# Head norms of a two-layer hybrid trunk: plain float32 sums of squares against rounded high and low parts, with logarithms and exponentials in pairs

### Which function is being tuned?

```python
def l2_norm(x):
    xf = x.astype(jnp.float32)
    return xf * lax.rsqrt(jnp.sum(xf * xf, axis=-1, keepdims=True) + EPS)
...
    for layer in range(DEPTH):                      # DEPTH = 2
        ... = split_columns(h @ w_in[layer])        # x: 256 tokens x 2048
        qkv_a = jax.nn.silu(causal_depthwise_conv(qkv_a, conv_a_w[layer]))
        q_a, k_a, v_a = (t.reshape(bsz, seq, GDN_HEADS, GDN_HEAD_DIM) for t in jnp.split(qkv_a, 3, axis=-1))
        ...
        o_a = gated_delta_rule(l2_norm(q_a), l2_norm(k_a), v_a, g, beta)   # 8 heads of 128
```

### What does the change do?

Each square is written twice: in float32 (nsq) and rounded to fp32r (nhi). VectorE takes their difference (nlo). TensorE sums nhi and nlo by two fp32r products into the same bank, instead of one float32 product. Odd norms use another pair of banks than even ones. Logarithms and exponentials are issued for two norms at a time. The sums stand at k-tiles 2, 6, 13 and 15 of the group instead of 2, 6, 10 and 14, and prep_k waits for all norms ahead of its first product instead of its second.

```diff
--- before.py
+++ after.py
@@ -240,6 +240,9 @@
         zsc = sb("zsc", 98, [CT, T])
         ztc = sb("ztc", 118, [4, T])
         nsq = [sb("nsq0", 195, [4, T]), sb("nsq1", 199, [4, T])]
+        nlo = [sb("nlo0", 195, [4, T], F32R), sb("nlo1", 199, [4, T], F32R)]
+        nhi = [sb("nhi0", 154, [4, T], F32R), sb("nhi1", 158, [4, T], F32R)]
+        ones_r = sb("ones_r", 84, [P], F32R)
 
         kn = sb("kn", 187, [2, T])
         vs = sb("vs", 191, [2, T])
@@ -351,6 +354,9 @@
             if len(ap.shape) == 2:
                 return ap.rearrange("p (g u s) -> p g u s", u=2, s=w)[:, :, upper, :]
             return ap.rearrange("p m (g u s) -> p m g u s", u=2, s=w)[:, :, :, upper, :]
+
+        def norm_ps(n):
+            return ps[:, 4:6, :] if n % 2 else ps[:, 6:8, :]
 
         block = ctx.enter_context(nc.Block())
 
@@ -725,14 +731,17 @@
                     if n >= 2:
                         act.wait_ge(sem("normed"), 4 * layer + n - 1)
                     at = 4 * NORM[n]
-                    A.activation(nsq[n % 2][:], qkv[:, at:at + 4], ACT.Square).then_inc(sem("nsq_ready"), 1)
-
-                def norm_rs(n):
-                    act.wait_ge(sem("norm_ss"), 4 * layer + n + 1)
-                    A.activation(nsq[n % 2][:], ps[:, 6:8, :].rearrange("p b (c t) -> p (b c) t", t=T), ACT.Ln,
-                                 bias=epsb[:, 1:2])
+                    A.activation(nsq[n % 2][:], qkv[:, at:at + 4], ACT.Square)
+                    A.activation(nhi[n % 2][:], qkv[:, at:at + 4], ACT.Square).then_inc(sem("nsq_ready"), 1)
+
+                def norm_rs(*ns):
+                    for n in ns:
+                        act.wait_ge(sem("norm_ss"), 4 * layer + n + 1)
+                        A.activation(nsq[n % 2][:], norm_ps(n).rearrange("p b (c t) -> p (b c) t", t=T), ACT.Ln,
+                                     bias=epsb[:, 1:2])
                     A.drain()
-                    A.activation(nsq[n % 2][:], nsq[n % 2][:], ACT.Exp, scale=-0.5).then_inc(sem("nrs_ready"), 1)
+                    for n in ns:
+                        A.activation(nsq[n % 2][:], nsq[n % 2][:], ACT.Exp, scale=-0.5).then_inc(sem("nrs_ready"), 1)
 
                 def yc_high(half):
                     act.wait_ge(sem("yc_ready"), 2 * layer + half + 1)
@@ -760,20 +769,18 @@
                         tanh_half(ctan[:], cacc[:]).then_inc(sem("conv_a_tanh"), 1)
                     else:
                         norm_sq(0)
-                        norm_sq(1)
                         rounds(hc, 1)
                         attend_out(1)
-                        norm_rs(0)
+                        norm_sq(1)
                         rounds(hc + 1, 2, 1)
+                        norm_rs(0, 1)
+                        rounds(hc + 3, 2, 3)
                         norm_sq(2)
-                        norm_rs(1)
-                        rounds(hc + 3, 2, 3)
                         yc_high(0)
                         norm_sq(3)
-                        norm_rs(2)
-                        rounds(hc + 5, 2, 1)
-                        norm_rs(3)
-                        rounds(hc + 7, 1, 3)
+                        rounds(hc + 5, 1, 1)
+                        norm_rs(2, 3)
+                        rounds(hc + 6, 2, 2)
                     hc += 2 * RING
                     if 1 <= n <= 6 and n != 5:
 
@@ -1154,17 +1161,21 @@
 
                 def norm_sums(n):
 
-                    pe.wait_ge(sem("nsq_ready"), 4 * layer + n + 1)
-                    if n:
-                        pe.wait_ge(sem("nrs_ready"), 4 * layer + n)
+                    pe.wait_ge(sem("nsq_split"), 4 * layer + n + 1)
+                    if n == 1:
+                        pe.wait_ge(sem("oc_ready"), 2 * L1)
+                    if n >= 2:
+                        pe.wait_ge(sem("nrs_ready"), 4 * layer + n - 1)
                     for b in range(2):
-                        mm = M.matmul(pb[2 + b], ones, nsq[n % 2][:, 2 * b:2 * b + 2].rearrange("p c t -> p (c t)"),
-                                      start=True, stop=True)
+                        for part in (nhi, nlo):
+                            mm = M.matmul(norm_ps(n)[:, b], ones_r[:],
+                                          part[n % 2][:, 2 * b:2 * b + 2].rearrange("p c t -> p (c t)"),
+                                          start=part is nhi, stop=part is nlo)
                     mm.then_inc(sem("norm_ss"), 1)
 
                 inside = {0: {1: [turn_misc, qk_sums], 4: [lambda: index_scores(0)]}, 2: {4: [lambda: turn_probs(0)]},
                           6: {10: [lambda: turn_probs(1)]},
-                          7: {4 * m + 2: [lambda m=m: norm_sums(m)] for m in range(4)}}
+                          7: {at: [lambda m=m: norm_sums(m)] for m, at in enumerate((2, 6, 13, 15))}}
                 for n in range(8):
                     if n not in (0, 2, 6):
                         steps[n % 4](n // 4)
@@ -1192,10 +1203,10 @@
                     def prep_k():
 
                         pe.wait_ge(sem("prep_in"), n1)
+                        pe.wait_ge(sem("nrs_ready"), 4 * L1)
                         block4(pb[0], lambda o, a, t, m: M.matmul(o, gb[:, m], c_("tri"), start=True, stop=True)
                                ).then_inc(sem("prep_rows"), 1)
 
-                        pe.wait_ge(sem("nrs_ready"), 4 * L1)
                         pe.wait_ge(sem("prep_wT"), n1)
                         block4(pb[3], lambda o, a, t, m: M.transpose(o, vs[:, a, t], ident))
                         block4(pb[2], lambda o, a, t, m: M.transpose(o, kn[:, a, t], ident)
@@ -1384,6 +1395,7 @@
             def pairv(pair):
                 return ps[:, 2 * pair:2 * pair + 2, :].rearrange("p b (c t) -> p (b c) t", t=T)
 
+            V.memset(ones_r[:].bitcast(F32), 1.0)
             V.memset(epsb[:, 0:1], EPS)
             V.memset(epsb[:, 1:2], 4 * EPS)
             V.memset(epsb[:, 2:3], P * EPS)
@@ -1875,6 +1887,12 @@
                     V.tensor_reduce(lss[:, 0], ub[:].rearrange("p c t -> p t c"), AX.X, ALU.add
                                     ).then_inc(sem("ln_tiles"), 1)
 
+                def norm_low(*ms):
+                    for m in ms:
+                        dve.wait_ge(sem("nsq_ready"), 4 * layer + m + 1)
+                        V.tensor_tensor(nlo[m % 2][:], nsq[m % 2][:], nhi[m % 2][:].bitcast(F32), ALU.subtract
+                                        ).then_inc(sem("nsq_split"), 1)
+
                 def norm_qk(*ms):
                     for m in ms:
                         part = slice(4 * NORM[m], 4 * NORM[m] + 4)
@@ -1882,15 +1900,19 @@
                         V.scalar_tensor_tensor(qkv[:, part], qkv[:, part], P ** -0.5 if NORM[m] < 2 else 1.0,
                                                nsq[m % 2][:], ALU.mult, ALU.mult).then_inc(sem("normed"), 1)
 
+                norm_low(0)
                 z_silu(0, 0, zsc)
                 dve.wait_ge(sem("masks_landed"), 16)
                 dve.wait_ge(sem("oc_ready"), 2 * L1)
                 V.scalar_tensor_tensor(oc[:, 0:4], oc[:, 0:4], 0.5, zsc[:, 0:4], ALU.mult, ALU.mult)
                 done("yc_ready")
+                norm_low(1)
                 norm_qk(0, 1)
                 V.drain()
                 prep_inputs(0)
+                norm_low(2)
                 split_yc(0)
+                norm_low(3)
                 norm_qk(2, 3)
                 V.drain()
                 z_silu(1, 1, zsc)
```

### What did one profiled run look like?

How to read it: one execution, slowest core, us unless ns; L and a number is a source line. 1 busy time by engine, 2 the same in 40 slices (tenths; PEclk the granted TensorE clock), 3 DMA queues, 4 the chain that set the end, 5 groups by cost and what they waited for, 6 DMA issues and landing times.

```text
span 2202.8 us, 37773 instructions
## 1 busy us (share of the span) xinstructions
PE 2141.9 (97%) x14842; PEld 1950.5 (89%) x14842; DVE 1226.9 (56%) x2153; ACT 959.8 (44%) x1056; POOL 1664.1 (76%) x676
## 2 busy tenths in 40 slices
PE   5899999999999999999989999999999999999999
PEld 3799999988889988788989999999788999888899
DVE  6959874857555454535562894656667445430110
ACT  3344444483333534444344444446533354444442
POOL 1568768766765898988868885877767679898876
PEclk8899999999999999999999999999999999999999
DMA  9976535444443699898965664554445358966654
GB/s 374 400 254 230 179 125 182 163 134 161 160 156 113 226 340 332 303 339 321 360 236 182 195 212 144 164 165 151 158 144 162 129 182 318 340 205 204 228 184 153
DMA packets 122202, 479.58 MB, mean 218 GB/s; under 512 B 13360, under 2 KB 17712, under 8 KB 109392
## 3 DMA queue, kind: packets, MB, share of 16 engines
q1 hardware_dynamic: 121904, 477.54, 62.1%
q10 hardware_dynamic: 160, 0.13, 0.0%
HBM read 471.19 MB, written 6.29 MB: 217 GB/s over the span
## 4 chain that ended last, share of the span: by engine, by line
PE 42%; POOL 30%; issue 23%; DVE 3%; ACT 1%; DVEq 1%; POOLq 0%; ACTq 0%; DMA 0%
POOL wl L536 30%; PE ps L937 13%; PE ps L938 13%; PE ps L939 13%; DVE score L1629 1%; ACT wh L557 0%; PE ps L1299 0%; POOLq L535 0%; PE ps L1306 0%; PE ps L1287 0%; PE ps L1233 0%; ACTq L734 0%; PE ps L1222 0%; PE ps L1255 0%; PE ps L1249 0%
## 5 line engine op out<-in xcount | busy, mean ns | idle before, releaser
L536 POOL TENSOR_TENSOR wl<-raw,wh 128x1024 fp32r<-128x1024 f32 x672 | 1663.9, 2489 | 525.7 <-ACT wh L557 523.8
L557 ACT CAST wh<-raw 128x1024 fp32r<-128x1024 f32 x672 | 703.7, 1050 | 1111.8 <-PE ps L939 861.8
L937 PE MATMUL ps<-ah,wh 128*128 128x256 f32 x3008 | 868.2, 289 | 20.4 <-DVE al L1499 14.1
L938 PE MATMUL ps<-al,wh 128*128 128x256 f32 x3008 | 856.7, 285 | 0.0
L939 PE MATMUL ps<-ah,wl 128*128 128x256 f32 x3008 | 856.4, 285 | 0.0
L937 PEld LDWEIGHTS ps<-ah,wh 128*128 128x128 f32 x3008 | 583.5, 194 | 27.1 <-DVE al L1499 14.4
L938 PEld LDWEIGHTS ps<-al,wh 128*128 128x128 f32 x3008 | 583.4, 194 | 4.2 <-issue 3.9
L939 PEld LDWEIGHTS ps<-ah,wl 128*128 128x128 f32 x3008 | 583.0, 194 | 0.0
L937 PE MATMUL ps<-wh,ah 128*128 128x512 f32 (+1 forms) x832 | 319.9, 384 | 0.9 <-POOL wl L536 0.9
L939 PE MATMUL ps<-wh,al 128*128 128x512 f32 (+1 forms) x832 | 317.2, 381 | 0.0
L938 PE MATMUL ps<-wl,ah 128*128 128x512 f32 (+1 forms) x832 | 317.0, 381 | 0.0
(11 more groups left out here) (280 smaller groups left out, 1705.2 us busy)
## 6 DMA issues: line engine op xcount, KB each, us to landing
raw<-w_piece SPq DMA_DIRECT2D x672, 512.0 KB, 3.4
modw<-w_ada SPq DMA_DIRECT2D x64, 1024.0 KB, 7.9
adaw<-w_first SPq DMA_DIRECT2D x32, 1024.0 KB, 8.3
gbias<-b_gate SPq DMA_DIRECT2D x24, 256.0 KB, 3.9
xs<-xt SPq DMA_DIRECT2D x2, 2048.0 KB, 12.9
skew<-stage SPq DMA_DIRECT2D x8, 256.0 KB, 4.6
bias<-skew SPq DMA_DIRECT2D x2, 1024.0 KB, 8.2
x<-xs SPq DMA_DIRECT2D x4, 512.0 KB, 6.2
```

The costliest lines, as they stand in the source:

```text
L536: nc.gpsimd.tensor_tensor(wl[:, s], raw[:, s], wh[:, s].bitcast(F32), ALU.subtract).then_inc(sem("w_split"), 1)
L557: A.copy(wh[:, s], raw[:, s]).then_inc(sem("w_rounded"), 1)
L937: M.matmul(o, lh, rh, start=start, stop=False, skip_group_check=True)
L938: M.matmul(o, lh, rr, start=False, stop=False, skip_group_check=True)
```

### How long did it take before?

| | |
|---|---|
| median of 3 runs | 2201.28 us (2201.27 to 2202.84) |
| the profiled execution, its span | 2204.61 us, 2202.8 us |
| busy, share of the span | PE 97%, PEld 89%, POOL 76%, DVE 56%, ACT 44% |
| chain that ended last | PE 42%, POOL 30%, issue 23%, DVE 3%, ACT 1% |
| 460 to 485 us: busy in 25 us | PE 24.75, ACT 24.19, DVE 13.09, POOL 12.27 |
| 1520 to 1545 us: busy in 25 us | PE 25.00, ACT 21.21, DVE 9.32, POOL 13.42 |
| granted TensorE clock in both | 1.00 |

### What was expected?

TensorE was taken to bound the kernel: per layer +9 to +9.5 us of waits against -4.3 saved, perhaps another 1 at prep_qk, gave +6, both layers +12, so 2213 us, range 2207 to 2219.

### What happened to the run time?

Slower: a run takes 0.81% more time than it did.

| | before | after |
|---|---|---|
| median of the runs | 2201.47 us (2200.46 to 2203.78, 6 runs) | 2219.32 us (2217.62 to 2223.52, 6 runs) |
| ratio to before | | 1.0081, 95% interval 1.0070 to 1.0091 |
| span of the profiled execution | 2202.8 us | 2217.3 us |

The kernel is slower by 17.85 us, 0.8%. The forecast was 2213 us, 2207 to 2219, with slower at 0.83.

The account below looks back on a forecast made before the run.

Parts of the forecast that it names:

- The waits: TensorE, per layer: about 2 us at norm 0, 5 at norm 2, 2 at prep_k, perhaps 1 at prep_qk.
- The path to norm 2: Before norm 2's sum: exponentials end near 478.7 us, scalings 480.2, then prep_inputs and subtraction until 486.9; TensorE waits 5 us.
- the 5.4 us of prep_inputs: VectorE, between the scalings and norm 2's subtraction: prep_inputs was to take 5.4 us more.
- The saving: Norm sums on TensorE: 0.85 us saved per norm, 3.4 per layer; with the 0.91 us wait gone, about -4.3.
- the forecast of 12: Whole kernel: both layers together 12 us slower, at +6 per layer.
- the forecast's 6: Per layer: 6 us slower, after added waits and savings.
- The way to the other side: VectorE reaches norm_low(2) before TensorE reaches k-tile 13; two layers gain about 4 us, 2197 us; faster by over 0.2%: 0.07.

Follow-up runs that it names:

- the first attempt to mend the order: The changed kernel with VectorE's subtractions for norms 2 and 3 moved ahead of prep_inputs(0), nothing else changed: 2218.76 us, ratio 1.0072 to the kernel before.

### Why the prediction had the side right and the size too small

**Main cause.** TensorE bounds the kernel, and the change makes it wait 10.0 us per layer (1.88 at norm 0, 4.96 at norm 2, 1.84 at prep_k and 1.33 at prep_qk) where it waited 0.91 before; the shorter sums save less than 3 us of it. The larger part comes from the split: each norm's sum now depends on a second square and a subtraction on VectorE. With the split alone in the old schedule the kernel took 2212.3 us against 2203.0; with everything but the split (pairs, separate banks, later sums, the early wait of prep_k) it took 2205.9. Together they cost 17.85 us. The largest single wait, 4.96 us at norm 2, was there only with both: norm 2's squares come after two logarithms and two exponentials, and the subtraction stands behind copies that meet GpSimd's pieces. With the squares ahead of what starts those pieces and the subtraction ahead of the copies, that wait fell to 0.66 us and the kernel took 2212.2 us against 2203.8. With norm 0's sum two k-tiles later its wait went and the kernel took 2215.0 against 2203.8.

**The waits were foreseen to within 0.4 us.** Forecast: about 2 us at norm 0, 5 at norm 2, 2 at prep_k, 1 at prep_qk. Measured: 1.88, 4.96, 1.84, 1.33. The path to norm 2 was right too: exponentials until 478.7 us, scalings, prep_inputs, subtraction, an end near 486.9 (measured 486.6). One term of it was right by luck: the 5.4 us of prep_inputs were read from the kernel before, where GpSimd slowed two of its copies, and the same two met GpSimd again.

**The saving was foreseen nearly right for three norms of four.** A sum was to hold TensorE 0.96 instead of 1.9 us, which would be 0.94 saved; the forecast put 0.85. Counted from the sum's start to the start of the group's next product, it held TensorE 1.72 to 1.79 us before and 1.01, 0.93 and 0.93 us at norms 0, 1 and 3 of layer 0, so 0.71 to 0.86 were saved. At norm 2 it took 1.88 us (486.66 to 488.54), and nothing was saved.

**The step that failed: the sum took every product at the full clock.** The prediction added the waits and subtracted the shorter sums, and put nothing for products that run slower behind a wait. After the 4.96 us in which TensorE did nothing the granted clock was 0.53 (484 to 488 us) and 0.61 (488 to 492), near the level of 1.2 GHz, and 1.00 again from 492. That made norm 2's sum 0.95 us longer and the twelve products after it 1.1 us (2.56 instead of 1.44): 2.05 us in layer 0. With this wait filled by products of no use and nothing else changed the clock stayed at 1.00, and from norm 2's first product to norm 3's it took 4.47 us, 0.42 of them a new wait, instead of 5.87; the kernel took 2216.5 against 2203.0 us, a loss of 13.5 instead of 17.85, but the intervals of the two ratios overlap, so what shows the price is the trace. In layer 1 the clock fell behind both waits: 1.5 us at norm 2 (0.68 from 1558 to 1562 us), where it came back sooner, and 1.5 behind norm 0's 1.88 us (0.57 from 1535 to 1539 us). So layer 1 lost 9.22 us against 8.25 in layer 0. Together that is 2.05 + 1.5 + 1.5, about 5 us of the 5.85 between the forecast of 12 and the measured 17.85.

The page "TensorE: Matmul & The Clock Gate" of the Trainium skill, section "HAM oscillation — how this bites in real kernels", describes a matmul loop whose waits for DMA send the clock down, so that the work behind each starts cold; the trace agrees, with VectorE in place of DMA. Its section "Wait — 56ns, not 53.3ns?" gives, from start to start for 512 columns, 426.7 ns at the low clock and 215.7 ns at the high one; the trace has 430 and 230 here, and the account goes by the trace.

**The account of layer 0.** It closes when everything is counted from start to start. A product of the group is recorded with 0.28 us but the next starts 0.12 after it, so an idle time in brackets is some 0.16 us shorter than what the wait costs, and a float32 sum holds TensorE less long than its record says. In the kernel before, norm 1:

```profile
469.37 1.96 PE L1161 MATMUL ps<-nsq,con 128*128 128x512 f32 x4
470.76 0.68 PE L937 MATMUL ps<-ah,wh 128*128 128x256 f32 x1
471.28 0.28 PE L938 MATMUL ps<-al,wh 128*128 128x256 f32 x1
```

From 469.37 to 471.28, less the 0.12 of the product between, the sum holds TensorE 1.79 us. Counted so, the four waits are 2.04 + 5.11 + 2.00 + 1.49 = 10.6 us, less 1.2 before; the four sums take 4.75 us instead of 7.08, 2.3 saved; the twelve slow products add 1.1. That gives 8.2 of 8.25 us. At the full clock it would be 6.2, the forecast's 6.

**The way to the other side didn't come.** VectorE was to reach norm 2's subtraction before TensorE reached k-tile 13. Even with the subtractions moved ahead of prep_inputs, and nothing else changed, it couldn't: the squares ended at 482.4 us, after TensorE's 481.6, and the subtraction then took 3.35 us. That kernel took 2218.8 against 2203.0 us.

### What carries over to other kernels?

A shorter product on the bounding engine is worth its saving only if its operands are ready when the engine arrives: count the added links on the other engines first, here 2.2 us of square and subtraction against 0.85 us saved. Price a wait of TensorE of some microseconds together with what runs at half clock behind it, here 1.5 to 2 us behind one of 5. Where a VectorE instruction with two operands in SBUF stands between a square and a sum, put its operands ahead of what starts GpSimd: begun inside GpSimd's piece, the subtraction of 1.2 us took over 3 here.

### What was not expected of the hardware?

- VectorE's subtraction, 1.21 to 1.23 us alone, took 3.35 and 3.22 us when it began inside a GpSimd tensor_tensor; the copy of kn took 2.58 us inside GpSimd's piece and 0.41 us outside it (with the subtractions moved ahead of prep_inputs). The page "SBUF — State Buffer" of the Trainium skill, section "Who interferes with whom", says that a VectorE instruction with two inputs in SBUF contends with one of GpSimd that reads SBUF, that a copy can contend as well, and that whoever issues first has the shared ports for its whole instruction. The trace agrees for the subtraction: begun at 482.39 us, it ended 1.1 us after GpSimd's piece (484.66). The prediction had the copies' durations from the kernel before, but not this reason, and the first attempt to mend the order failed on it.
- A wait of 1.88 us was followed by the lowered clock in some places and not in others: in the kernel after the clock stood at 1.00 from 464 to 468 us in layer 0, and at 0.57 from 1535 to 1539 in layer 1, behind the same wait of 1.88 us at the same place of the program. With norm 2's wait filled it was the other way round (0.70 from 464 to 468 us in layer 0, 1.00 from 1535 to 1539 in layer 1). A fall cost 1.5 us each time, so a part of the loss changes from one execution to the next; what decides it isn't shown.
- The same instructions from 532.6 to 1032.9 us took 3.4 us more in the profiled execution of the kernel before than in that of the kernel after, with 2.4 us of waits for GpSimd against 0.9; why it waited more isn't known.
